# Value stage of a hybrid decoder layer: four value units and four weighted sums at a time instead of two and two

### Which function is being tuned?

```
q, k, v, f_logit, z_attn, x_lru, z_lru = split(rmsnorm(x, norm_g) @ w_in)
s = q_t.k_s * Dh**-0.5 + c_t - c_s          # c: running sum of log forget gates, causal
p = softmax(s)
attn = p @ v
attn = rmsnorm(attn) * silu(z_attn)
...
x = x + concat(attn, lru) @ w_out
return rmsnorm(x, final_norm_g)
```

### What does the change do?

It changes the order of the value stage from two and two to four and four, in the list of units and on TensorE alike, and gives it what this needs: four banks (6, 7, 1, 3) in place of two, and four buffers for G in place of two. `weigh(k)` waits for the copy of G of chunk k-4 instead of k-2, and the copy waits for `values(k-4)`. The number of matmuls, copies and loads stays. The four slots of the split input stay too. Since the list of units is changed, some units take another buffer, and the tensors laid behind G move by 4 KB per partition.

```diff
+SUM_BANK = (6, 7, 1, 3)
...
-    units += [("ZA", KC - 1)] + [("OL", i) for i in range(OL_EARLY)] + [("xn", 0), ("xn", 1)]
-    for k in range(0, KC, 2):
-        units += [("V", k), ("V", k + 1)] + [("xn", k + 2), ("xn", k + 3)] * (k + 2 < KC)
+    units += [("ZA", KC - 1)] + [("OL", i) for i in range(OL_EARLY)] + [("xn", k) for k in range(4)]
+    for k in range(0, KC, 4):
+        units += [("V", k + i) for i in range(4)] + [("xn", k + 4 + i) for i in range(4)] * (k + 4 < KC)
...
-        G = after_scores("G", [P, 2, NH, OWN])
+        G = after_scores("G", [P, 4, NH, OWN])
...  weigh(k)
-                if k >= 2:
-                    pe.wait_ge(G_ready, k - 1)
+                if k >= 4:
+                    pe.wait_ge(G_ready, k - 3)
-                dst = bank[:, 6 + k % 2, :].rearrange("p (h j r) -> p j h r", j=TT, h=NH)
+                dst = bank[:, SUM_BANK[k % 4], :].rearrange("p (h j r) -> p j h r", j=TT, h=NH)
...  values(k)
-                        mm = nc.tensor.matmul(bank[rows, 2, b * P:(b + 1) * P], G[:, k % 2, h, :],
+                        mm = nc.tensor.matmul(bank[rows, 2, b * P:(b + 1) * P], G[:, k % 4, h, :],
...  TensorE's order
-            weigh(0)
-            weigh(1)
+            for k in range(4):
+                weigh(k)
             pe.wait_ge(zA_ready, 1)
-            for k in range(0, KC, 2):
-                values(k)
-                values(k + 1)
-                if k + 2 < KC:
-                    weigh(k + 2)
-                    weigh(k + 3)
+            for k in range(0, KC, 4):
+                for i in range(4):
+                    values(k + i)
+                if k + 4 < KC:
+                    for i in range(4):
+                        weigh(k + 4 + i)
...  G_part(k)
-                if k >= 2:
-                    act.wait_ge(*used(("V", k - 2)))
-                activate(G[:, k % 2, :, :], bank[:, 6 + k % 2, :].rearrange("p (h o) -> p h o", h=NH),
+                if k >= 4:
+                    act.wait_ge(*used(("V", k - 4)))
+                activate(G[:, k % 4, :, :], bank[:, SUM_BANK[k % 4], :].rearrange("p (h o) -> p h o", h=NH),
                          ACT.Copy, scale=col(V_G, k)).then_inc(G_ready, 1)
```

### What did one profiled run look like?

The page is one execution under the profiler, slowest core; times in us unless marked ns, Lnnn a source line. Parts: engine busy times, 40 slices in busy tenths (PEclk is TensorE's granted clock), DMA queues, the critical chain, the costliest instruction groups (busy, mean ns, idle before and its releaser), DMA issues.

```text
span 309.0 us, 4471 instructions; the slowest of 8 cores (306.2 to 309.0 us)
## 1 busy us (share of the span) xinstructions
PE 291.5 (94%) x1750; PEld 201.6 (65%) x1750; DVE 149.8 (48%) x203; ACT 140.5 (45%) x227; POOL 98.5 (32%) x77
## 2 busy tenths in 40 slices
PE   0798999999999999999899999999999999999992
PEld 0575666663676666666467867777835998998371
DVE  0567742337951911379988316693397332120221
ACT  2747463225208332960764468732436643442121
POOL 5157544400261513689215414691000000000010
PEclk9999999999999999999999999999999999999998
DMA  5999857878276385676899969989999999999302
GB/s 104 357 292 328 288 209 274 273 271 271 69 270 201 90 262 198 204 204 205 248 303 348 356 217 302 335 265 344 331 325 282 377 309 336 338 334 317 126 2 68
DMA packets 23685, 79.06 MB, mean 256 GB/s; under 512 B 2800, under 2 KB 3184, under 8 KB 23664
## 3 DMA queue, kind: packets, MB, share of 16 engines
q1 hardware_dynamic: 22912, 77.34, 76.2%
q10 hardware_dynamic: 752, 1.43, 1.8%
HBM read 78.24 MB, written 0.52 MB: 255 GB/s over the span
## 4 chain that ended last, share of the span: by engine, by line
PE 80%; ACT 5%; DMA 5%; DVE 4%; issue 3%; SPq 2%; DVEq 0%; ACTq 0%
PE bank L441 12%; PE bank L443 11%; PE bank L442 11%; PE bank L474 11%; PE bank L728 7%; PE bank L717 5%; DMA raw_ring<-in_XA 5%; PE bank L584 5%; PE bank L628 3%; PE bank L630 3%; PE bank L631 3%; PE bank L596 3%; PE bank L772 2%; ACT r_gate L786 2%; DVE u L1325 2%
## 5 line engine op out<-in xcount | busy, mean ns | idle before, releaser
L441 PE MATMUL bank<-xT,w_hl_ring 128*128 128x512 f32 x128 | 52.1, 407 | 10.7 <-DVE w_hl_ring L1226 9.9
L442 PE MATMUL bank<-xT,w_hl_ring 128*128 128x512 f32 x128 | 50.7, 396 | 0.0
L443 PE MATMUL bank<-xT,w_hl_ring 128*128 128x512 f32 x128 | 50.5, 394 | 0.0
L474 PE MATMUL bank<-raw_ring,own_g 128*64 128x512 f32 x168 | 41.1, 601 | 0.0
L441 PEld LDWEIGHTS bank<-xT,w_hl_ring 128*128 128x128 f32 x128 | 24.5, 191 | 23.9 <-DVE w_hl_ring L1226 9.9
L1111 POOL TENSOR_TENSOR u_hl<-u,u_hl 128x512 fp32r<-128x512 f32 x8 | 16.3, 2038 | 60.8 <-ACT u_hl L786 60.8
L1107 POOL TENSOR_TENSOR sq_sum<-sq_sum,sq 128x512 f32<-128x512 f32 x15 | 25.4, 1690 | 28.9 <-ACT sq L786 27.6
L1208 DVE TENSOR_TENSOR w_hl_ring<-raw_ring,w_hl_ring 128x1024 fp32r<-128x1024 f32 x15 | 18.8, 1252 | 26.7 <-ACT w_hl_ring L786 26.7
L1178 POOL TENSOR_TENSOR y<-y,gain_out 128x512 f32<-128x512 f32 x1 | 1.3, 1270 | 87.0 <-ACT junk L786 87.0
L443 PEld LDWEIGHTS bank<-xT,w_hl_ring 128*128 128x128 f32 x128 | 24.5, 191 | 5.4
L442 PEld LDWEIGHTS bank<-xT,w_hl_ring 128*128 128x128 f32 x128 | 24.5, 191 | 4.7
(11 more groups left out here) (218 smaller groups left out, 558.6 us busy)
## 6 DMA issues: line engine op xcount, KB each, us to landing
raw_ring<-in_Q SPq DMA_DIRECT2D x16, 512.0 KB, 6.7
raw_ring<-in_ZL SPq DMA_DIRECT2D x16, 512.0 KB, 5.8
raw_ring<-in_KT SPq DMA_DIRECT2D x10, 512.0 KB, 10.5
raw_ring<-in_ZA SPq DMA_DIRECT2D x10, 512.0 KB, 9.8
raw_ring<-in_XB SPq DMA_DIRECT2D x8, 512.0 KB, 5.4
raw_last<-in_OA SPq DMA_DIRECT2D x8, 512.0 KB, 19.1
raw_ring<-in_x SPq DMA_DIRECT2D x7, 512.0 KB, 9.2
raw_ring<-in_XA SPq DMA_DIRECT2D x7, 512.0 KB, 9.7
```

The costliest lines, as they stand in the source:

```text
L441: nc.tensor.matmul(dst, a_hi, b_hi, start=start, stop=False)
L442: nc.tensor.matmul(dst, a_hi, b_lo, start=False, stop=False)
L443: return nc.tensor.matmul(dst, a_lo, b_hi, start=False, stop=stop)
L474: mm = nc.tensor.matmul(bank[rows, b, :], own_g[:, k, :], raw(n)[:, g * S:(g + 1) * S], start=k == 0, stop=k == KC - 1)
```

### How long did it take before?

| | before |
|---|---|
| time, median of 3 | 310.59 us (310.38 to 311.17) |
| time of the profiled execution | 310.75 us |
| its span (slowest core, core 5) | 309.0 us; the cores 306.2 to 309.0 |
| TensorE busy | 291.5 us, 94% of the span |
| VectorE, ScalarE, GpSimd busy | 48%, 45%, 32% |
| mean granted TensorE clock | 0.993 to 0.997 |

### What was predicted before the run?

TensorE's own instruction spacing in the value stage was taken as the bound. Switches 1.12 plus waits for G 0.40 made 1.52 us, so 310.59 - 1.5 = 309.1 us, range 308.5 to 310.2.

### What happened to the run time?

Run time went down by 0.55%.

The changed kernel takes 309.24 us (median of 23 runs) where the kernel before takes 311.1 us in the same series. The ratio of the two is 0.9945, 95% interval 0.9930 to 0.9959: 0.55% faster, about 1.7 us. Two executions of either kernel had cores at a lower granted clock and took 336 us or more; the ratio leaves them out, the medians don't. The profiled execution took 308.7 us, its span is 307.0 us (core 1).

A forecast was written before the change was run, and what follows sets the result against it.

The forecast's parts named there:

- item 1: Value stage on TensorE: four W-to-V and four V-to-W switches go, saving 0.36 and 0.76, together 1.12 us.
- item 2: Second value unit of each block no longer waits for its copy of G: 0.05 us eight times, 0.40 us.
- All boundaries inside must be 0.89: Sign in the value blocks: every start-to-start step between value units inside a block takes 0.89 us.
- item 3: Four banks and looser buffer waits in the value stage: 0, with ±0.1 us for instructions in banks 1 and 3.
- item 4: Input split on ScalarE and VectorE during a value block: low part ready with slack 1.66 us, cost 0.
- rival C: Input split piles up after a block of sums and weigh(k+4) waits for lo_ready: slower, 317.6 us in full; chance 0.06.
- items 5, 6: Stage start (earlier input splits delay zA_ready) and reordered loads on SyncE's queue: cost 0 each.
- item 6: Reordered loads: SyncE's loads get there 1.5 us sooner, leaving over 6 us before OA 13 to 15; cost 0.
- Rival A: Value stage: only the switches pay, by smaller terms, 0.92 us, giving 309.7 us; chance 0.15.
- B: Switch cost returns at unit boundaries inside a block or later, such as late loads: 310.3 to 310.9 us; chance 0.11.
- D: More won than counted because the tail or the loads gain too: 308.5 us; chance 0.05.

The follow-up runs named there:

- the pairs with the sums ahead: Changed kernel with TensorE in pairs, sums running two chunks ahead of values; stage 46.60 or 46.61 us, ratio 0.9982 to the kernel before.
- the late copy: Kernel before, with a small 128-column copy on ScalarE ahead of every odd chunk's copy of G; stage 48.94 to 48.96 us.

### Why the prediction held, point by point

**What bounds the stage.** Right. TensorE's own spacing set it, and what was won in the stage arrived at the end (23.9 and 24.0 us behind it).

**Switches** (item 1): foreseen 8 fewer for 1.12 us. Eight fewer gave 8 x 0.15 = 1.20. The two directions were sized wrongly, 0.09 and 0.19 instead of 0.15 each; one error nearly cancels the other, since as many of each went.

**The wait for G** (item 2): foreseen 0.40; by the sum above 0.52 on the slowest core and 0.41 to 0.53 over all. The mechanism stands, but the reading of it was wrong in one step. I took the 0.94 of each block's first value unit, less 0.89, for the wait. Units whose G is long there show the same 0.92 or 0.93 when they are first: that is the price of entering the block. The wait sat in the second unit instead. Its loads began only 0.03 us ahead of its matmuls, and it took 0.89 where a unit with its 0.11 of lead takes 0.87; so my reference of 0.89 held part of the wait, and with it a part was booked as V-to-W. "All boundaries inside must be 0.89" was a miss: they are 0.87. The right way to the number was the pair as a whole, 1.97 against 1.90, and no row of before shows the 1.90. That the 0.40 came out near is in part luck: it was read at the wrong unit.

**Banks and buffers** (item 3): 0, measured 0 for them alone.

**The split of the inputs** (item 4): cost 0, and the forecast slack of 1.66 us was 1.6. The mechanism of rival C is real; it was 1.6 us away.

**The loads, the start** (items 5, 6): no wait of TensorE for either in the stage's waits. Behind the stage the loads did not end sooner than before. In this stretch the DMA's share was 0.21 before and is 0.66 now:

```profile
288.00:290.00 2.00, 2.00 (x12) 0.72 (x10) 0.16 (x1) 0.11 (x1) 0.00 (x0) 1.00 0.66 268
```

They end near 290, and OA 13 to 15 are first used at 294.96 instead of 297.09. That leaves some 5 us where item 6 foresaw over 6, and it still costs nothing.

**Stage and time.** 45.94 foreseen, 45.75 measured: 0.19 short, about 0.08 of it from the switches and 0.12 from the wait. 309.1 us foreseen; the ratio on 310.59 gives 308.9. The loads' idle "by issue" fell from 7 to 3, the blocks have 64 records and 3.65 us, as foreseen. Rival A (only switches, 0.92) is refuted by the pairs with the sums ahead and by the late copy; B's return of the cost inside the block didn't come, units there are even shorter. D's gain in the tail or the loads didn't come either; what was won beyond the 1.51 us lies in the stage.

### What carries over to other kernels?

Where TensorE is "busy" all the time and still the bound, read the starts: put a unit of each kind next to itself and next to the other kind, and the differences price the order. Group work of one tile width as far as buffers allow, and put at least one unit between a copy and its reader. Price a small wait by the whole block with and without it, not by the unit that seems to carry it, because a wait that eats the lead of the weight loads is paid in the units behind it.

### What was unexpected in the hardware?

- Changing the tile width from 128 to 64 weight columns and back cost 0.30 us at a granted clock of 1.00 (2.4 GHz), by the rows half in each direction. Stages with 3, 7, 13 and 29 changes (45.17, 45.75, 46.60 and 49.02 us) give 0.14 to 0.15 for each one more. At equal width, from the split type to float32 and back, it was 0.02 us.
- Where the weight loads began 0.03 instead of 0.11 us ahead of their matmuls, the same unit of 16 matmuls took 0.89 instead of 0.87 us. A wait too short to be named by the profile showed only there and in the length of the pair.
- From the end of ScalarE's copy to the weight load that waits for it passed 0.11 us, in the kernel before and in the one with the late copy.
